# Half of w_out loaded at the end of the sample attention, and four smaller moves, in a one-core hybrid decoder layer

## The chip, the cores and the metric

The kernel runs on one core of one Trainium2 chip (trn2). The metric is the device time of one launch in microseconds; the kernel before has a median of 1500.03 us in 3 runs (1499.24 to 1502.81). All arithmetic that matters here is float32.

## What is computed

One layer for 1024 prompt tokens and 64 sample tokens (8 sequences of 8), width 1024. After a norm, one projection feeds a sparse softmax attention and a retention; the sample tokens' attention reads a paged cache of keys and values. Both results are joined, multiplied by w_out and added to the input. A router then gives each token two of 32 experts. Cut to what the change touches:

```python
mix = jnp.concatenate([att.reshape(b, t, ATT_W), ret], axis=-1).astype(out_dtype)
hp = hp + mix @ w_out                      # _merge: output projection, residual
u  = _rmsnorm(hp, ln2_g[l])
_, g_top = lax.top_k(softmax(u @ w_group), 1)        # one of 4 groups
e_val, e_idx = lax.top_k(softmax(el_g), TOP_EXPERTS) # two of its 8 experts
h = silu(u @ w_gate[e]) * (u @ w_up[e])
y = sum over the token's experts of combine * (h @ w_down[e])
out = hp + y
```

## The kernel before, in words

The program is a row of stages, each a block in which every engine has its own instruction list. A block ends with a barrier of all engines, and each group of semaphores that is given back (`stage_semaphores`, L68) adds a clear by GpSimd and another barrier. The stages are `first_norm_and_index`, `gate_and_scores`, `mixers`, `prompt_attention`, a small block of `load_constants` (L2224, here three copies on VectorE at L2256), `sample_attention`, `output_projection` and `experts`. The order inside a stage is written out by hand; an engine does its list in order and waits on semaphores.

- `first_norm_and_index`: per tile of 128 tokens, ScalarE squares, VectorE scales (`norm`), TensorE turns the tile, VectorE multiplies by the gain `g` (`take_turned`, L193). VectorE's first instruction waits for `g_loaded` (L181).
- `mixers` has two rooms `z` for the projected rows, which are the buffers `qk_s` and `va_s`. The three copies put the sample's queries, keys and values there, since the buffers that they come from are given up before the sample attention.
- `prompt_attention`: 32 units; VectorE adds bias and takes maxima once TensorE has the first scores (L1303).
- `sample_attention`: GpSimd gathers 64 pieces of keys and values into a ring of 12 slots (`s_ring`, L1379). SP, the queue of plain transfers, only loads bias rows at the start (L1368).
- `output_projection` (L1587): SP loads w_out in four quarters of 1 MB (`o_w`, L1640), x in two alternating rooms (`o_x`, L1645), the router's weights, and the first four experts' weights. TensorE multiplies the sample's 64 rows first (`project_sample`, L1664), in step with the four quarters, then the eight tiles (`project_half`, L1671), with `turn` (L1682), `logits` (L1696), `rank` and `enter` of the tile before in between. VectorE does per tile: `add` (L1842), `norm` (L1848 to L1851, which makes `o_xn`, stored by GpSimd at L1883), `find_places` of the tile before (it starts with the copy `o_ranks`, L1810, and ends with two `o_of_unit`, L1825), `take_turned` (L1766) and `choose` (from L1783). `LAST` is the ninth tile.
- `experts` (L1887): GpSimd gathers rows of `xn` into `e_xg` (L2003) in units of 128 rows, three units a round, eight rounds. Rows whose token number is out of bounds aren't written, so VectorE sets the three units of `e_xg` to zero first (L2211, semaphore `blank`). TensorE turns (L2072), multiplies (L2103, L2088); ScalarE copies the product to `e_y` (L2126); GpSimd copies the row numbers to `e_rows` (L2008) and scatters `e_y` (L2011). At the end each token's two rows are read back and added.

## Time and profile before

| | |
|---|---|
| median of 3 runs | 1500.03 us (1499.24 to 1502.81) |
| the profiled execution | 1496.7 us, span 1494.5 us |
| TensorE busy | 1346.8 us, 90% of the span |
| VectorE busy | 807.7 us, 54% |
| ScalarE busy | 492.9 us, 33% |
| GpSimd busy | 166.1 us, 11% |
| mean granted clock of TensorE | 0.953 |

In the rows, PE is TensorE, PEld its weight load, DVE VectorE, ACT ScalarE, POOL GpSimd, and SPq, POOLq, PEq the instruction queues. A time is in us from the start of the span, a mean or a min/median/max in ns. "<-" in brackets names what ended the idle time before a row. L74 is the barrier helper.

### The profile page before, as it was taken

What the parts mean: (1) busy time and instruction counts of PE and PEld (TensorE: products, weight loads), DVE (VectorE), ACT (ScalarE), POOL (GpSimd) and SP (SyncE); (2) the same over time, 40 slices, a digit from 0 to 9 for tenths busy, and PEclk for the clock granted to TensorE, in tenths of its full rate; (3) what the DMA queues carried; (4) which work ended last, traced back from release to release, by engine and by line L of the source; (5) the groups of instructions that cost most, each with busy time, mean ns of one, the idle gap of its engine ahead of it and who ended that gap; (6) DMA issues with size and microseconds to landing.
All of it is one profiled execution on the core that took longest, in us unless ns stands there. A gap on an engine that the chain in (4) does not pass through costs nothing. (4 is left out here: it accounts for less than half of the span.)

```text
span 1494.5 us, 23471 instructions
## 1 busy us (share of the span) xinstructions
PE 1346.8 (90%) x8829; PEld 696.5 (47%) x8829; DVE 807.7 (54%) x2192; ACT 492.9 (33%) x945; POOL 166.1 (11%) x220
## 2 busy tenths in 40 slices
PE   7899999999989999989995999889993999999970
PEld 5534455555554444446653776535552333333320
DVE  3344275788677789766774666426665311111106
ACT  3244234543556772256662333210001111111110
POOL 0110000000000000000004333000001133321110
PEclk9999998999999999999997999989996999999995
DMA  7346020001040000400008999676311699999939
GB/s 186 111 146 183 28 58 1 1 1 29 1 169 19 20 29 14 148 8 2 2 1 272 419 419 420 289 250 255 136 43 48 229 396 415 407 406 408 411 146 358
DMA packets 78075, 257.13 MB, mean 172 GB/s; under 512 B 31970, under 2 KB 33794, under 8 KB 57336
## 3 DMA queue, kind: packets, MB, share of 16 engines
q1 hardware_dynamic: 54144, 149.20, 27.6%
q0 software_dynamic: 20992, 98.85, 17.0%
q10 hardware_dynamic: 2848, 7.88, 1.4%
q8 instruction: 55, 0.90, 0.2%
q14 instruction: 36, 0.29, 0.1%
HBM read 235.64 MB, written 32.75 MB: 180 GB/s over the span
## 5 line engine op out<-in xcount | busy, mean ns | idle before, releaser
L677 PE MATMUL x_psZ<-w,uT 128*128 128x512 f32 (+1 forms) x960 | 366.2, 563 | 1.6 <-PEq L74 1.6
L677 PEld LDWEIGHTS x_psZ<-w,uT 128*128 128x128 f32 (+1 forms) x960 | 159.6, 184 | 180.8 <-issue 175.4
L2103 PE MATMUL e_psG<-e_wgu,e_xT 128*32 128x512 f32 x1536 | 171.3, 598 | 2.8 <-DVE e_xT L2156 1.6
L2165 DVE TENSOR_TENSOR e_h<-e_gate,e_psG 128x256 f32<-128x256 f32 x24 | 14.7, 613 | 234.4 <-ACT e_gate L2133 234.4
L1671 PE MATMUL o_ps<-o_w,k_mixT 128*128 128x512 f32 x256 | 116.1, 600 | 0.0
L1140 DVE TENSOR_SCALAR_CACHE_REDUCE x_junk<-sc,x_mid 128x384 bf16<-128x384 f32 (+3 forms) x128 | 109.2, 909 | 1.1
L2103 PEld LDWEIGHTS e_psG<-e_wgu,e_xT 128*32 128x32 f32 x1536 | 48.5, 110 | 108.4 <-issue 108.4
L2088 PE MATMUL e_psY<-e_wd,e_hT 128*32 128x512 f32 x768 | 87.4, 595 | 1.1 <-ACT e_hT L2139 1.1
L1396 PE MATMUL s_psK<-k_identity,s_ring 128*128 128x128 f32 x512 | 65.6, 284 | 17.3 <-DMA s_ring<-in_cache_k,k_quarter_id 17.0
L395 PE MATMUL x_psG<-uT,k_mixT 128*128 128x384 f32 (+1 forms) x192 | 72.7, 498 | 3.8 <-PEq L74 3.8
L1119 ACT ACTIVATE mask_s<-sc_s,x_nmid 64x2112 bf16<-64x2112 f32 x32 | 65.7, 2052 | 21.4 <-DVE x_nmid L1136 21.3
L1396 PEld LDWEIGHTS s_psK<-k_identity,s_ring 128*128 128x128 f32 x512 | 59.1, 147 | 23.8 <-DMA s_ring<-in_cache_k,k_quarter_id 22.2
L1475 ACT ACTIVATE s_kcT<-s_psK 128x512 f32<-128x512 f32 x64 | 37.3, 594 | 97.0 <-PE s_psK L1396 97.0
L1671 PEld LDWEIGHTS o_ps<-o_w,k_mixT 128*128 128x128 f32 x256 | 46.3, 190 | 47.9 <-issue 47.7
L660 POOL DMA_DIRECT2D out<-x_nat x9 | 5.0, 551 | 521.2 <-DVE x_nat L1009 521.2
L2133 ACT ACTIVATE e_gate<-e_psG 128x256 f32<-128x256 f32 x24 | 9.2, 385 | 158.0 <-PE e_psG L2103 158.0
L1119 ACT ACTIVATE mask_s<-sc,x_nmid 128x1024 bf16<-128x1024 f32 x64 | 59.8, 935 | 2.1
L2126 ACT ACTIVATE e_y<-e_psY 128x1024 f32<-128x1024 f32 x24 | 24.6, 1024 | 100.8 <-PE e_psY L2088 100.8
L1277 ACT ACTIVATE w<-a_psT 128x512 f32<-128x512 f32 (+3 forms) x96 | 43.3, 486 | 41.0 <-PE a_psT L1227 40.8
L1507 DVE COPY s_kcT<-s_psK 128x512 f32<-128x512 f32 x64 | 43.4, 689 | 23.4 <-PE s_psK L1396 23.3
L1303 DVE CUSTOM_DVE_ANT_0 uT<-a_psS,w 128x1024 f32<-128x1024 f32 (+7 forms) x64 | 48.3, 755 | 10.2 <-PE a_psS L1211 9.7
L1266 ACT ACTIVATE uT<-uT,a_neg 128x1024 f32<-128x1024 f32 (+7 forms) x64 | 49.5, 773 | 10.4 <-DVE a_neg L1306 10.2
(354 smaller groups left out, 1995.4 us busy)
## 6 DMA issues: line engine op xcount, KB each, us to landing
e_wgu<-in_w_gate SPq DMA_DIRECT2D x32, 1024.0 KB, 8.9
e_wgu<-in_w_up SPq DMA_DIRECT2D x32, 1024.0 KB, 13.0
e_wd<-in_w_down SPq DMA_DIRECT2D x32, 1024.0 KB, 13.8
w<-in_w_in SPq DMA_DIRECT2D x6, 2048.0 KB, 9.0
skew<-bias_rows SPq DMA_DIRECT2D x8, 576.0 KB
n_x<-in_x_prompt SPq DMA_DIRECT2D x8, 512.0 KB, 4.2
w<-skew SPq DMA_DIRECT2D x8, 512.0 KB, 5.7
o_w<-in_w_out SPq DMA_DIRECT2D x4, 1024.0 KB, 7.5
```

The source lines that it names most:

```text
L395: mm = nc.tensor.matmul(psG[q % 2][:, :width(t)], w[:, k, b * P:(b + 1) * P], A["uT"][:, k, t * P:t * P + width(t)], start=(k == 0), stop= ...
L677: mm = nc.tensor.matmul(psZ[u % 2][rows, :of.stop - of.start], A["uT"][:, k, cols_of(i)], w[:, c, k, of], start=(k == 0), stop=(k == KD - ...
L1119: nc.scalar.activation(junk_act[:n, :view(i).shape[1]], view(i), ACT.Sign, bias=nmid[:n, i:i + 1], accum_out=count[:n, i:i + 1]).then_inc( ...
L1140: nc.vector.tensor_scalar(junk[:, junk_at[j]:junk_at[j + 1]], view(i), mid[:, i:i + 1], None, ALU.is_ge, ALU.add, accum_out=count[:, i:i + ...
L1266: nc.scalar.activation(prob[:, u % 2, hh, :n], logit[:, hh, :n], ACT.Exp, bias=neg[:, hh:hh + 1], accum_out=total[:, u % 2, hh:hh + 1]).th ...
L1277: nc.scalar.activation(probT[:, u % 2, hh, b0:b0 + nb, :], psT[:, t % 2, :nb, :], ACT.Copy).then_inc(t_taken, 1)
L1303: nc.vector.tensor_tensor_reduce(logit[:, hh, :n], psS[hh][:, :n], T["bias"][:, h, off:off + n], 1.0, NEG, ALU.add, ALU.max, peak[:, hh:hh ...
L1396: mm = nc.tensor.transpose(psK[:, pr, r * P:(r + 1) * P], ring[:, slot, r, pair(pr)], A["identity"][:, :])
L1507: nc.vector.tensor_copy(kcT[:, c % 2, pr, :], psK[:, pr, :]).then_inc(k_taken[1], 1)
L1671: mm = nc.tensor.matmul(ps[:n, i % 2, half * 512:(half + 1) * 512], A["mix"](tile(i))[:, k, :], w[:, k, half * 512:(half + 1) * 512], star ...
L2088: mm = nc.tensor.matmul(psY[strip(s), c * 512:(c + 1) * 512], hT[:, slot, f, strip(s)], wd[:, slot_of(slot, s), f, c * 512:(c + 1) * 512], ...
L2103: mm = nc.tensor.matmul(psG[strip(s), v, :].rearrange("p (c f) -> p c f", c=2), xT[:, v, k, strip(s)], wgu[:, slot_of(v, s), :, k, :], sta ...
```

## The change

- The three copies move into `prompt_attention`, as VectorE's first instructions; the block between the attentions is gone. The copies go into one buffer `qkv_s`, which later also holds the sample's `h` rows.
- `w_head`, the first 512 rows of w_out, is a buffer of its own, loaded by SP in the sample attention, once the last gather of its ring has landed. `w_tail` is the other half, in two pieces, loaded where w_out was. The experts' stage uses `w_head` as `e_y` and `w_tail` as `e_xg`. x's even room is now the buffer of the sample's mask.
- The last tile's turned copy is taken before its norm, and its ranks are copied before both.
- GpSimd zeroes all of `w_tail` (4096 elements a partition) after the last tile's product, and VectorE's three memsets go.
- The two iotas come after the first and the second gather; the scatter's index copy comes before its wait for `y_taken`, and behind a wait for the scatter of the unit's round before.
- `g_loaded` is waited for at the first `take_turned`.

```diff
@@ first_norm_and_index, DVE
-            dve.wait_ge(g_loaded, 16)
...
                 dve.wait_ge(turned, i + 1)
+                if i == 0:
+                    dve.wait_ge(g_loaded, 16)
@@ prompt_attention, DVE
+            nc.vector.tensor_scalar(A["qaT_s"], A["att"](NT), 1.0, 0.0, ALU.mult, ALU.add).then_inc(sample_taken, 1)
+            nc.vector.tensor_scalar(A["kaT_s"], A["ka"](NT), 1.0, 0.0, ALU.mult, ALU.add).then_inc(sample_taken, 1)
+            nc.vector.tensor_scalar(A["va_s"][:NS, :], A["va"][:NS, NT, :], 1.0, 0.0, ALU.mult, ALU.add).then_inc(sample_taken, 1)
             for u, (i, pr) in enumerate(units):
@@ sample_attention, SP
+            last = len(loads) - 1
+            sp.wait_ge(slot_loaded[last % SLOTS_K], 16 * (last // SLOTS_K + 1))
+            sp.dma_start(A["w_head"][:, :, :], S["w_out"][:KD // 2 * P, :].rearrange("(k p) n -> p k n", p=P)).then_inc(A["w_head_loaded"], 16)
@@ output_projection, SP and PE
-            for q in range(KD // 2):
-                sp.dma_start(w[:, 2 * q:2 * q + 2, :], S["w_out"][2 * q * P:(2 * q + 2) * P, :].rearrange("(k p) n -> p k n", p=P)
-                             ).then_inc(w_loaded[q], 16)
+            for q in range(KD // 4):
+                of_q = S["w_out"][(KD // 2 + 2 * q) * P:(KD // 2 + 2 * q + 2) * P, :]
+                sp.dma_start(w_tail[:, 2 * q:2 * q + 2, :], of_q.rearrange("(k p) n -> p k n", p=P)).then_inc(w_loaded[q], 16)
...
-                    if k % 2 == 0:
-                        pe.wait_ge(w_loaded[k // 2], 16)
+                    if k == 0:
+                        pe.wait_ge(A["w_head_loaded"], 16)
+                    if k >= KD // 2 and k % 2 == 0:
+                        pe.wait_ge(w_loaded[(k - KD // 2) // 2], 16)
@@ output_projection, DVE
-            for i in range(TILES):
+            for i in range(LAST):
                 add(i)
                 norm(i)
...
-                if i >= 1 and i < LAST:
+                if i >= 1:
+                    take_rank(i - 1)
                     find_places(i - 1)
-                if i < LAST:
-                    take_turned(i)
-                    choose(i)
+                take_turned(i)
+                choose(i)
+            add(LAST)
+            take_rank(LAST - 1)
+            take_turned(LAST)
+            norm(LAST)
             find_places(LAST - 1)
-            take_turned(LAST)
             choose(LAST)
+            take_rank(LAST)
             find_places(LAST)
@@ output_projection, GpSimd
+            pool.wait_ge(y_ready, TILES)
+            nc.gpsimd.memset(w_tail[:, :, :], 0.0).then_inc(blank, 1)
+            pool.wait_ge(blank, 1)
             pool.wait_ge(xn_stored[0], 16 * ((TILES + 1) // 2))
@@ experts, GpSimd
-                if isinstance(n, int) and n < UNITS:
-                    pool.wait_ge(blank, n + 1)
...
-            def scatter(v, column, n):
-                pool.wait_ge(y_taken, n + 1)
+            def scatter(v, column, n, stored_before):
+                if not (isinstance(n, int) and n < UNITS):
+                    pool.wait_ge(y_stored[v], stored_before)
                 nc.gpsimd.tensor_copy(rows[:, v:v + 1], M["place"][:, column]).then_inc(rows_ready, 1)
                 pool.wait_ge(rows_ready, n + 1)
+                pool.wait_ge(y_taken, n + 1)
@@ experts, DVE
-            for v in range(UNITS):
-                V.memset(xg[:, v, :], 0.0).then_inc(blank, 1)
@@ build
-            load_constants(nc, "l4_", [], [(A["qaT_s"], A["att"](NT), 1.0, 0.0), (A["kaT_s"], A["ka"](NT), 1.0, 0.0),
-                                    (A["va_s"][:NS, :], A["va"][:NS, NT, :], 1.0, 0.0)])
```

In `choose` the first of two independent products no longer waits before the second.

The order of VectorE (DVE) at the last tile, before:

```order
L1842 TENSOR_TENSOR k_mixT<-o_ps,o_x 128x1024
L1848 TENSOR_SCALAR o_rstd<-o_ms 128x1
L1850 RECIPROCAL o_rstd<-o_rms 128x1
L1851 TENSOR_SCALAR o_xn<-k_mixT,o_rstd 128x128x8
L1810 COPY o_ranks<-lg_ps 128x32
L1812 TENSOR_TENSOR o_prod<-r_pick,o_ranks 128x64
...
L1825 TENSOR_SCALAR o_of_unit<-k_expert_id,o_unit,o_value 128x24 x2
L1766 TENSOR_TENSOR o_uT<-o_psT,k_ln_gT 128x1024
L1783 TENSOR_SCALAR o_lgs<-lg_ps,o_rstd 128x36
```

and with the change:

```order
L1861 TENSOR_TENSOR k_mixT<-o_ps,mask_s 128x1024
L1824 COPY o_ranks<-lg_ps 128x32
L1781 TENSOR_TENSOR o_uT<-o_psT,k_ln_gT 128x1024
L1867 TENSOR_SCALAR o_rstd<-o_ms 128x1
L1869 RECIPROCAL o_rstd<-o_rms 128x1
L1870 TENSOR_SCALAR o_xn<-k_mixT,o_rstd 128x128x8
L1831 TENSOR_TENSOR o_prod<-r_pick,o_ranks 128x64
...
L1844 TENSOR_SCALAR o_of_unit<-k_expert_id,o_unit,o_value 128x24 x2
L1798 TENSOR_SCALAR o_lgs<-lg_ps,o_rstd 128x36
```

The turned copy `o_uT`, on which TensorE's logits wait, moved from behind `o_of_unit` to ahead of the norm.

GpSimd (POOL) from the last stores of `o_xn` into the experts' stage, before:

```order
L1883 DMA xn_rows<-o_xn 128x1024 x8
L1601 UNCONDITIONAL_BRANCH
L73 ISA
L1991 UNCONDITIONAL_BRANCH
L2049 ISA
L2049 IOTA e_tok 128x9 x2
L2003 DMA e_xg<-xn_rows,m_token 128x1024 x4
```

and with the change:

```order
L1906 DMA xn_rows<-o_xn 128x1024 x8
L1911 MEMSET w_tail 128x4096
L1611 UNCONDITIONAL_BRANCH
L73 ISA
L2020 UNCONDITIONAL_BRANCH
L2030 DMA w_tail<-xn_rows,m_token 128x1024
L2057 ISA
L2057 IOTA e_tok 128x9
L2030 DMA w_tail<-xn_rows,m_token 128x1024
L2057 IOTA e_tok 128x9
L2030 DMA w_tail<-xn_rows,m_token 128x1024 x2
```

A memset of 4096 elements came in behind the stores, and the first gather now stands ahead of the iotas.

## Rows read from the trace of the kernel before

**Rows 1.** Busy us by engine in stretches, granted clock, DMA share, GB/s
```profile
core 0: us, PE busy (x) PEld busy (x) DVE busy (x) ACT busy (x) POOL busy (x), PEclk, DMA share, GB/s
972.00:978.00 6.00, 0.00 (x0) 0.00 (x0) 1.25 (x8) 0.00 (x0) 0.70 (x2) 0.64 0.66 219
978.00:981.00 3.00, 2.78 (x8) 0.77 (x8) 0.00 (x0) 0.00 (x0) 0.00 (x0) 0.50 1.02 415
1060.00:1120.00 60.00, 60.00 (x228) 33.15 (x227) 39.24 (x136) 4.13 (x10) 2.14 (x4) 1.00 0.17 60
```
**Rows 2.** Timeline between the attentions: start, us, engine, line, instruction, idle before
```profile
785.98 0.29 DVE L2256 TENSOR_SCALAR qk_s<-k_mixT 128x256 f32<-128x256 f32 x1 [1.18 <-PEq L74]
...
788.24 0.31 DVE L1491 MEMSET s_qd<- 128x128 f32 x2 [1.44 <-PEq L74]
788.85 1.01 POOL L1379 DMA_INDIRECT s_ring<-in_cache_k,k_quarter_id  x1 [153.74 <-POOLq L74]
```
**Rows 3.** Timeline, start of the output projection
```profile
973.12 0.07 DVE L1832 MEMSET o_before<- 128x16 uint32 x1 [0.96 <-PEq L74]
...
978.22 8.21 PE L1664 MATMUL o_ps<-o_w,k_mixT 128*64 128x512 f32 x24 [6.49 <-DMA o_w<-in_w_out]
...
981.05 0.19 PEld L1664 LDWEIGHTS o_ps<-o_w,k_mixT 128*64 128x64 f32 x2 [0.83 <-DMA o_w<-in_w_out]
...
987.38 1.94 PE L1664 MATMUL o_ps<-o_w,k_mixT 128*64 128x512 f32 x8 [0.95 <-DMA o_w<-in_w_out]
...
989.25 7.13 PE L1671 MATMUL o_ps<-o_w,k_mixT 128*128 128x512 f32 x16
```
**Rows 4.** Timeline at the last tile of the output projection
```profile
1126.44 1.16 PE L1682 MATMUL o_psT<-k_identity,k_mixT 128*128 128x128 f32 x8 [1.25 <-DVE k_mixT L1842]
...
1127.61 0.15 DVE L1848 TENSOR_SCALAR o_rstd<-o_ms 128x1 f32<-128x1 f32 x1 [1.22 <-ACT o_xn L1753]
...
1128.23 1.35 DVE L1851 TENSOR_SCALAR o_xn<-k_mixT,o_rstd 128x1024 f32<-128x1024 f32 x1
1129.35 0.24 DVE L1810 COPY o_ranks<-lg_ps 128x32 f32<-128x32 f32 x1
...
1129.87 0.53 POOL L1883 DMA_DIRECT2D xn_rows<-o_xn  x1 [16.40 <-DVE o_xn L1851]
...
1131.68 0.63 DVE L1825 TENSOR_SCALAR o_of_unit<-k_expert_id,o_unit,o_value 128x24 f32<-128x24 f32 x2
...
1137.29 0.26 DVE L1783 TENSOR_SCALAR o_lgs<-lg_ps,o_rstd 128x36 f32<-128x36 f32 x1 [3.72 <-PE lg_ps L1696]
```
**Rows 5.** Timeline, start of the experts
```profile
1148.74 0.91 DVE L2211 MEMSET e_xg<- 128x1024 f32 x1 [1.37 <-PEq L74]
...
1150.99 1.09 POOL L2003 DMA_INDIRECT e_xg<-xn_rows,m_token  x1 [2.19 <-POOLq L1998]
```
**Rows 6.** Timeline, the last scatter
```profile
1450.87 1.02 ACT L2126 ACTIVATE e_y<-e_psY 128x1024 f32<-128x1024 f32 x1 [3.92 <-PE e_psY L2088]
...
1453.10 0.98 POOL L2011 DMA_INDIRECT y_rows<-e_y,e_rows  x1 [0.86 <-POOL e_rows L2008]
```
**Rows 7.** Timeline, VectorE's first instruction of the prompt attention
```profile
645.01 1.23 DVE L1303 CUSTOM_DVE_ANT_0 uT<-a_psS,w 128x1024 f32<-128x1024 f32 x1 [8.13 <-PE a_psS L1211]
```
**Rows 8.** The ring's tile, 930 to 972 us: ns min/median/max, first and last start
```profile
L1379 POOL DMA_INDIRECT s_ring<-in_cache_v,k_quarter_id x3: 939/939/939, 930.2 to 935.1; - x3
...
DMA to landing us min/median/max: 27.8/27.9/28.0
```
**Rows 9.** One line (790 to 792 us), timeline, and groups by form (busy, mean ns)
```profile
L1498 DVE COPY s_qd<-qk_s x2: 178/265/352, 790.8 to 791.2; 64x32 f32<-64x32 f32 x2
...
790.16 0.98 POOL L1379 DMA_INDIRECT s_ring<-in_cache_k,k_quarter_id  x1 [0.31 <-issue]
...
L2043 POOL TENSOR_SCALAR e_second<-m_place 128x18 uint32<-128x18 uint32 x1 | 0.3, 317 | 0.1
L1877 POOL MEMSET o_nobody<- 128x18 uint32 x1 | 0.1, 115 | 37.0 <-POOLq L74 37.0
...
L2455 POOL MEMSET const-float32-0.0<- 128x1 f32 x1 | 0.1, 99 | 0.2 <-issue 0.2
```

More of the change, by code:

```diff
@@ L590, in mixers @@
         by_pair = lambda piece: piece.rearrange("p (a t) -> p a t", a=PAIRS)
[L591 removed]
+        z = [X["qkv_s"][:, :D - W], A["va_s"]]
         nat = sb("nat", [P, 2, W])
@@ L1603, in output_projection @@
         sem = stage_semaphores(nc, ctx, "o_")
-        w = sb("w", [P, KD, D])
+        w_tail = A["w_tail"]
+        w = lambda k, of: (A["w_head"][:, k, of] if k < KD // 2 else w_tail[:, k - KD // 2, of])
         wr = sb("wr", [P, KD, NR])
-        x = sb("x", [P, 2, D])
+        x_1 = sb("x", [P, D])
+        x = lambda i: (x_1 if i % 2 else A["x_room"])[:rows(i), :D]
         h = lambda i: M["h"](tile(i))[:rows(i), :]
@@ L1628, in output_projection @@
         both_ready, rank_ready, placed, listed, total_ready = (sem(n) for n in ("both_ready", "rank_ready", "placed", "listed", "total_ready"))
-        w_loaded = [sem(f"w{q}_loaded") for q in range(KD // 2)]
+        w_loaded = [sem(f"w{q}_loaded") for q in range(KD // 4)]
         wr_loaded, y_ready, h_ready = sem("wr_loaded"), sem("y_ready"), sem("h_ready")
@@ L1644, in _ @@
                     sp.wait_ge(h_ready, i - 1)
-                sp.dma_start(x[:rows(i), i % 2, :], S["x_rows"](tile(i))).then_inc(x_loaded[i % 2], 16)
+                sp.dma_start(x(i), S["x_rows"](tile(i))).then_inc(x_loaded[i % 2], 16)
                 if i == 1:
@@ L1670, in project_half @@
                 for k in ks:
-                    mm = nc.tensor.matmul(ps[:n, i % 2, half * 512:(half + 1) * 512], A["mix"](tile(i))[:, k, :], w[:, k, half * 512:(half + 1) * 512],
+                    mm = nc.tensor.matmul(ps[:n, i % 2, half * 512:(half + 1) * 512], A["mix"](tile(i))[:, k, :], w(k, slice(half * 512, (half + 1) * 512)),
                                           start=(k == 0), stop=(k == KD - 1))
@@ L1803, in choose, with take_rank @@
                 link(V.tensor_tensor(R["second_gap"][:n, tile(i):tile(i) + 1], peaks[:n, 2:3], peaks[:n, 1:2], ALU.subtract))
+            def take_rank(i):
+                dve.wait_ge(rank_ready, i + 1)
+                V.tensor_copy(ranks[:rows(i), :], rank_ps(i)).then_inc(rank_taken, 1)
             def find_places(i):
                 n = rows(i)
-                dve.wait_ge(rank_ready, i + 1)
                 r = R["rank"][:n, :, tile(i)]
-                V.tensor_copy(ranks[:n, :], rank_ps(i)).then_inc(rank_taken, 1)
                 dve.wait_ge(rank_taken, i + 1)
@@ L1841, in add @@
                 for group, of in column_groups(tile(i), D):
-                    ins = nc.vector.tensor_tensor(h(i)[:, of], ps[group, i % 2, of], x[:rows(i), i % 2, of], ALU.add)
+                    ins = nc.vector.tensor_tensor(h(i)[:, of], ps[group, i % 2, of], x(i)[:, of], ALU.add)
                 ins.then_inc(h_ready, 1)
@@ L1919, in experts @@
         hT = sb("hT", [P, UNITS, K2, P])
-        y = sb("y", [P, UNITS, D])
+        y = A["w_head"][:, :UNITS, :]
         psX = ctx.enter_context(nc.psum_tensor("e_psX", [P, 2, 4, P], F32))
@@ L2046, in overflow @@
                     pool.wait_ge(second_ready, 2)
-            for c in range(2):
-                nc.gpsimd.iota(tok[:, c, :], [[P, TILES]], base=c * TOK, channel_multiplier=1).then_inc(tok_ready, 1)
             last = rounds(pool, body, unrolled=5, between=overflow)
@@ L2056, in _ @@
             for v in range(UNITS):
-                scatter(v, bass.ds(last * UNITS + v, 1), last * UNITS + v)
+                scatter(v, bass.ds(last * UNITS + v, 1), last * UNITS + v, last * 16)
             for v in range(UNITS):
@@ L2354, in build @@
         bc = lambda ap, n: ap.to_broadcast([P, n])
-        sample = top.enter_context(ExitStack())
-        X["junk_act"] = sb(sample, "mask_s", [P, NK], BF16)
+        X["junk_act"] = sb(top, "mask_s", [P, NK], BF16)
         A["mask_s"] = X["mask_s"] = X["junk_act"][:NS, :]
-        A["qk_s"] = sb(sample, "qk_s", [P, 2, PAIRS, NS])
-        A["qaT_s"], A["kaT_s"] = A["qk_s"][:, 0, :, :], A["qk_s"][:, 1, :, :]
-        A["va_s"] = sb(sample, "va_s", [P, W])
+        A["x_room"] = X["junk_act"][:, :].bitcast(F32)
+        X["qkv_s"] = sb(top, "qkv_s", [P, D])
+        A["qaT_s"], A["kaT_s"] = (X["qkv_s"][:, j * PAIRS * NS:(j + 1) * PAIRS * NS].rearrange("p (a t) -> p a t", a=PAIRS) for j in range(2))
+        A["va_s"] = X["qkv_s"][:, D - W:]
         with ExitStack() as early:
```

61 lines of the change are left out of this document (18 added, 43 removed).

## Prediction

> **What bounds the kernel now.** I first read busy time by stretch. From 1060 to 1120 us TensorE is busy 60.00 of 60 us with a granted clock of 1.00, so the body of the output projection is TensorE-bound and nothing that only shortens VectorE's work there counts [rows 1]. From 972 to 978 TensorE does nothing, its clock falls from 1.00 (mean 0.64), and from 978 to 981 it works at 0.50, which is 1.2 GHz [rows 1]. So the change can only act at the joints between stages. I read these in order of time, in the timeline, asking at each what ends the idle time of the engine that goes on last.
>
> Joint 1, prompt attention to sample attention: VectorE idles 1.18 us, the three copies of the extra block run from 785.98, it idles 1.44 us again, and the next block starts at 788.24 [rows 2]. Joint 2, sample attention to output projection: the block starts at about 973.1, but TensorE waits for the first quarter of w_out until 978.22, for the second until 981.05 and for the last until 987.38; tile work starts at 989.25 [rows 3]. Joint 3 is the routing of the last tile: a chain on VectorE [rows 4]. Joint 4: the experts' first gather begins 2.25 us after VectorE's first memset [rows 5]. After it TensorE's chain runs to the end with small gaps, so a shift of joint 4 reaches the end. Joint 5 is the last scatter [rows 6].
>
> **Joint 1: a block less.** Gone are 1.18 us (block end and two releases), the copies (785.98 to 788.24 - 1.44 = 786.80) and 1.44 us (block end and two releases), 3.44 us together. One block end with three releases stays. A block end with one release costs 0.96 [rows 3] and with two 1.18 to 1.44 [rows 2], so with three I take 1.7 (1.4 to 1.9). Gain **1.75** (1.5 to 2.0). The copies are the first work of VectorE in prompt attention. There it idled 8.13 us before its first instruction [rows 7]; under 1 us of copies lies inside. If that cover were gone they would cost some 0.8.
>
> **Joint 2: half of w_out ahead.** SP issues the 2 MB when the last value gather has landed: issued at 935.1 and 27.9 us to landing gives 963.0 [rows 8]. Two quarters landed 981.05 - 973.1 = 8 us after issue [rows 3], so w_head lands at about 971, ahead of the block at 973.1. No gather is left to be slowed. The remaining two quarters are then the first in their queue and land where the first two did, at 978.2 and 981.05. The last quarter of the sample's projection took 989.25 - 987.38 = 1.87 us at full clock, and would take about twice that at 0.50. From 973.2: two quarters at full clock to 976.9, a wait to 978.2, the third to 980.1, the last from 981.05 to 982.9. If the clock is at 0.50 for part of it, the end is 983.4 to 985. I take 983.1 for 989.25: **6.1** (4.2 to 6.4). x and the router weights queue behind 2 MB in place of 4 and come earlier by as much, so the shift holds through the TensorE-bound tiles. The move of x's even half to another room costs nothing: same bytes, same issue.
>
> **Joint 3: the last tile.** Now the order on VectorE is add (until TensorE's transposes at 1126.44), norm (1127.61 to 1129.58), ranks, find_places to 1132.3, then the turned tile, and TensorE's logits make VectorE wait until 1137.29 [rows 4]. The transposes take 1.16 us, to 1127.60. New order: add ends 1126.42, ranks to 1126.7, turned tile 1127.65 to 1128.9, norm 1.97 us to 1130.9, find_places without its copy 2.7 us to 1133.6. The logits are long ready, and choose starts at 1133.65: 3.64 earlier. The link dropped in choose is worth below 0.1.
>
> Against that stands GpSimd's memset of w_tail. It waits for the last tile's product, which is there before the add, but is queued behind the store of xn, issued 0.3 us after the norm and taking 0.53 [rows 4]: start at about 1131.8. Its duration isn't in the trace. Bounds: the memsets of 1 and of 18 elements took 99 and 115 ns, 0.94 ns for each further element [rows 9], which makes 4096 elements 4.0 us; the tensor_scalar of 18 elements took 317 ns, at most 17.6 ns each, 72 us. I take the low end, since it is the same operation: to 1135.8 or a little before.
>
> Does it hold up VectorE? The copies s_qd<-qk_s, small fp32 instructions from SBUF to SBUF, took 352 and 178 ns at 790.79; the first ended at 790.79 + 0.35 = 791.14, which is where GpSimd's gather of 790.16 + 0.98 ended [rows 9]. So the trace shows one such instruction waiting for GpSimd's to end. In find_places only the two of_unit tensor_scalar are of that kind; they move from 1131.68 by the same 1.33 us as the step's start, to 1133.0 [rows 4]. They would stand until 1135.8, take their 0.63, and choose starts at 1136.45 in place of 1137.29. So joint 3 is worth **0.9** with the hold-up and 3.6 without. I take the hold-up, since the one row that can tell shows it. The Trainium skill, SBUF — State Buffer, section "Who interferes with whom", speaks against the change here: VectorE instructions in a two-port mode (copy and tensor_scalar in SBUF) and GpSimd share a port pair as an exclusive lock for a whole instruction. By that rule the gain of this joint is 0.9, without it 3.6. The Trainium skill, GPSIMD Engine Reference, section 4.1 (Engine selection), calls one-input work there roughly line-rate, some 3.4 us for this memset at its 1.2 GHz (an estimate); the sum would be 0.6 better.
>
> **Joint 4: no memset ahead of the gather.** Now VectorE's memset starts at 1148.74, and the gather that waits for it (and for two iotas) runs from 1150.99 [rows 5]. In the sample block GpSimd's first gather ran 0.61 after VectorE's first instruction (788.85 against 788.24 [rows 2]). So it starts at about 1149.2: **1.8** (1.2 to 2.2). The iotas now lie between gathers 1 and 3, which nobody needs before TensorE's first product is through.
>
> **Joint 5: the scatter's index copy ahead.** Now y is copied out by 1450.87 + 1.02 = 1451.89 and the scatter runs at 1453.10; between lie the index copy and 0.86 idle behind it [rows 6]. With the copy done while TensorE works, I leave some 0.3. **0.9** (0.35 to 1.05). The added wait on y_stored is for a scatter a whole round older; behind it on GpSimd are only the same scatter and the next gather. In earlier rounds nobody waits for a scatter.
>
> **The start.** Moving g_loaded's wait lets VectorE's first instruction run earlier, but the first turned tile is taken behind the second tile's norm, which hangs on x's second tile. **0**, with 0 to 0.5.
>
> **Sum.** 1.75 + 6.1 + 0.9 + 1.8 + 0.9 = 11.45 us off. The profiled execution took 1496.7 (span 1494.5), 0.2% below the median of 1500.03; differences carry over, so 1500.03 - 11.45 = **1488.6**.
>
> **Rivals.**
> 1. GpSimd's memset holds nobody up. For it: a single copy is thin evidence, and the of_unit instructions have 24 elements and pointers. Then 2.7 more: 1485.9. Chance 0.32.
> 2. The early half comes too late or the clock works against it: w_head landing after 973.1 (the margin is some 2 us), or TensorE at 0.50 through the sample's projection. For it: TensorE did work at 0.50 from 978. Against: it idles only about 1.4 us at this joint now. Joint 2 falls to about 3.5, 2.6 less: 1491.2. Chance 0.13.
> 3. The change doesn't do what it says: w_head isn't early since it waits for the last gather and then shares the queues. At worst it lands with the old first quarter, joint 2 is worth 1, and 1493.7 results. The DMA engines are almost idle after the last gather, so 0.03.
> 4. Slower: GpSimd's memset runs near the tensor_scalar's rate and holds VectorE's of_unit until it ends. With duration T, VectorE goes on at 1131.8 + T instead of 1133.0. Joint 3 is then 3.6 - (T - 1.2), and the whole gain 14.15 - (T - 1.2): gone at T = 15.35 us, 3.7 ns per element. At half the upper bound, T = 36, the time is 1520.7. The memset rows speak against it. Chance 0.02.
> The forecast itself has 0.5.
>
> **How the numbers follow.** A measurement of this kernel can tell 0.3% (4.5 us) from no change. Forecast and rivals 1 to 3 all lie below 1495.5, save for the ends of rival 3 and noise: faster 0.95, same 0.03, slower 0.02. The forecast's terms at their good ends (2.0, 6.4, 0.9, 2.2, 1.05, and 0.5 at the start) give 1487.0, at their bad ends (1.5, 4.2, 0.9, 1.2, 0.35) 1491.9. Rival 1 at its good ends is 1484.3, and rival 2 lies at 1491.2. With 0.2 left out beyond both ends (the far ends of rivals 2 to 4, and noise) the range is 1484.3 to 1491.9.
>
> **What would show it right or wrong.** No block of three copies between the attentions, and the sample block's first memset about 1.7 us after prompt attention's last copy. TensorE's first product of the projection within 0.3 us of the block's start, and the first full tile 9.8 us after it, not 16.1. On VectorE, of_unit of the last but one tile long (over 1 us in place of 0.30), ending with GpSimd's memset: if it is 0.30, rival 1. The memset's row at about 4 us. First gather 0.6 us into the experts' block. The forecast is wrong if the projection's tiles show new idle time on TensorE, or if the sum of the joints doesn't arrive at the end because a weight transfer of the experts becomes the wait.

## The result and the profile after

| | kernel before | changed kernel |
|---|---|---|
| first measurement, median (runs) | 1500.56 us (4; 1499.24 to 1502.81) | 1490.14 us (4; 1487.72 to 1492.32) |
| ratio, 95% interval | | 0.9946 (0.9923 to 0.9970): 8.1 us less (4.5 to 11.6) |
| second measurement, median (runs) | 1500.09 us (17; 1493.61 to 1504.37) | 1490.28 us (6; 1485.84 to 1491.49) |
| ratio, 95% interval | | 0.9929 (0.9904 to 0.9955): 10.7 us less |
| profiled execution, time (span) | 1496.7 (1494.5) us | 1492.32 (1490.5) us |

The forecast was 1488.6, 11.45 us less. The first ratio gives 1500.03 x 0.9946 = 1491.93, just past the slow end of the range (1484.3 to 1491.9); the medians of the same runs differ by more, 10.4 us. The intervals of both measurements hold the forecast. Over all runs of this study the means are 1499.3 (51 runs of before in three later sets) and 1489.8 (10 runs of the change): **9.5 us less**, with a standard error of 0.8. So some 2 us of the forecast did not arrive, and in the two profiled executions only 1494.5 - 1490.5 = 4.0 did. Where did the rest go? I set the starts of the same instructions side by side, stage by stage. The rows of the changed kernel's timeline, in order of time:

The start, TensorE's matmuls (start, us, engine, line, instruction, idle time before and what ended it):
```profile
8.29 1.97 PE L233 MATMUL n_psX<-k_identity,n_xn 128*128 128x128 f32 x8 [8.29 <-DVE n_xn L190]
12.77 1.97 PE L233 MATMUL n_psX<-k_identity,n_xn 128*128 128x128 f32 x8 [2.51 <-DVE n_xn L190]
14.52 5.93 PE L244 MATMUL n_psZ<-kaF,uT 128*128 128x324 f32 x16
20.29 1.04 PE L233 MATMUL n_psX<-k_identity,n_xn 128*128 128x128 f32 x8
```
In the kernel before the first of these rows began at 10.52, the product took 4.53 us from 14.66, and the fourth row began at 19.02. The first tile is turned 2.2 us earlier now, TensorE then stands for 2.51 us, and the sixteen matmuls behind take 5.93. Taken one by one, the first six of them start 0.54 us apart and the last ten 0.27; in the kernel before all sixteen start 0.27 apart. A factor of two is the ratio of TensorE's two clock levels, so I read the slow ones as run at 1.2 GHz. The granted clock can't confirm it: its record begins at 17.35 us in this profile, and the views print 1.00 for what lies ahead of it.

Prompt attention and joint 1, VectorE and GpSimd:
```profile
642.86 0.29 DVE L1297 TENSOR_SCALAR qkv_s<-k_mixT 128x256 f32<-128x256 f32 x1 [3.21 <-PEq L74]
...
647.77 1.23 DVE L1309 CUSTOM_DVE_ANT_0 uT<-a_psS,w 128x1024 f32<-128x1024 f32 x1 [4.09 <-PE a_psS L1212]
...
789.23 0.31 DVE L1501 MEMSET s_qd<- 128x128 f32 x2 [1.68 <-PEq L74]
789.83 1.00 POOL L1389 DMA_INDIRECT s_ring<-in_cache_k,k_quarter_id  x1 [151.97 <-POOLq L74]
```
The copies lie in idle time: VectorE still waits 4.09 us behind them, where it waited 8.13 in all [rows 7]. Between the attentions VectorE idles 1.68 us, where 3.44 lay [rows 2]. The three copies behind the last tile's work are gone.

Sample attention's tail and joint 2:
```profile
963.71 0.40 SPq L1378 DMA_DIRECT2D w_head<-in_w_out  x1
...
977.04 0.39 DVE L1548 COPY k_mixT<-s_psV 64x32 f32<-64x32 f32 x2 [0.57 <-PE s_psV L1452]
978.31 0.91 SPq L1654 DMA_DIRECT2D w_tail<-in_w_out  x2
...
978.36 6.10 PE L1679 MATMUL o_ps<-w_head,k_mixT 128*64 128x512 f32 x16 [1.35 <-PEq L74]
...
986.77 1.94 PE L1679 MATMUL o_ps<-w_tail,k_mixT 128*64 128x512 f32 x8 [0.59 <-DMA w_tail<-in_w_out]
...
988.63 1.55 PE L1686 MATMUL o_ps<-w_head,k_mixT 128*128 128x512 f32 x3
```
TensorE begins with the block, on w_head, at 1.2 GHz (granted clock 0.50 from 978 to 981, as in the kernel before [rows 1]), and the first full tile comes 988.63 - 978.39 = 10.2 us after the block's start, not 16.1 [rows 3]. But the block itself starts 5.3 us later than before (973.12), and the stretches say why (busy time per engine, granted clock, DMA share, GB/s):
```profile
955.00:960.00 5.00, 3.40 (x61) 1.82 (x61) 2.18 (x11) 2.15 (x2) 0.00 (x0) 0.94 0.92 382
960.00:977.00 17.00, 13.01 (x154) 8.93 (x152) 3.40 (x6) 0.00 (x0) 0.00 (x0) 0.50 0.39 141
```
The same view of the kernel before:
```profile
955.00:960.00 5.00, 2.88 (x58) 1.73 (x54) 2.49 (x11) 2.15 (x2) 0.00 (x0) 1.00 0.90 370
960.00:972.00 12.00, 8.28 (x150) 5.96 (x150) 3.18 (x8) 0.00 (x0) 0.00 (x0) 0.86 0.04 14
```
The last sums of values ran at 1.2 GHz from 960 us to the end of the block in this execution, and mostly at 2.4 GHz in that of before. The block took 4.3 us more. The prediction had no term for it.

The last tile, joint 3:
```profile
1124.49 1.23 DVE L1861 TENSOR_TENSOR k_mixT<-o_ps,mask_s 128x1024 f32<-128x1024 f32 x1
...
1130.89 3.53 POOL L1911 MEMSET w_tail<- 128x4096 f32 x1
1131.04 0.20 DVE L1837 TENSOR_REDUCE o_unit<-o_past 128x2 f32<-128x48 f32 x1
1131.28 0.16 DVE L1838 SCALAR_TENSOR_TENSOR o_place<-o_unit,o_at 128x2 f32<-128x2 f32 x1
1131.47 0.42 DVE L1841 TENSOR_TENSOR o_at_place<-o_place_id,o_place 128x256 f32<-128x256 f32 x1
1131.93 2.86 DVE L1844 TENSOR_SCALAR o_of_unit<-k_expert_id,o_unit,o_value 128x24 f32<-128x24 f32 x2
1134.83 0.26 DVE L1798 TENSOR_SCALAR o_lgs<-lg_ps,o_rstd 128x36 f32<-128x36 f32 x1
```
Three VectorE instructions run at their usual length inside GpSimd's memset, and the two of_unit, 0.63 us in the kernel before, take 2.86: until the memset ends at 1134.42, and 0.4 beyond. The choice begins 10.34 us after the last add, where it was 12.13: the add of before began at 1125.16, the choice at 1137.29 [rows 4].

Joints 4 and 5:
```profile
1145.87 1.28 ACT L2169 ACT_TABLE_LOAD   x1 [17.39 <-PEq L74]
1146.81 1.07 POOL L2030 DMA_INDIRECT w_tail<-xn_rows,m_token  x1 [12.39 <-POOLq L2025]
...
1446.33 1.02 ACT L2155 ACTIVATE w_head<-e_psY 128x1024 f32<-128x1024 f32 x1 [3.92 <-PE e_psY L2117]
...
1448.20 0.98 POOL L2040 DMA_INDIRECT y_rows<-w_head,e_rows  x1 [4.02 <-ACT w_head L2155]
```
The first gather comes 0.94 us after ScalarE's first instruction of the block; in the kernel before that one stood at 1148.46 and the gather at 1150.99 [rows 5], 2.53 later. The last scatter comes 1448.20 - 1447.35 = 0.85 behind the last copy of y, where it was 1.21 [rows 6].

By stage, in us between the starts of the same instructions (of the last copy and the scatter: y's copy start to scatter start):

| stretch | before | changed | difference |
|---|---|---|---|
| start to the gate's first matmul | 65.88 | 67.13 | +1.25 |
| gate's stage, and the mixers to prompt attention's first score | 574.22 | 575.72 | +1.50 |
| prompt attention and joint 1 | 148.14 | 146.38 | -1.76 |
| sample attention, first memset to last copy | 183.53 | 187.81 | +4.28 |
| last copy to the first full tile (joint 2) | 17.48 | 11.59 | -5.89 |
| full tiles to the last add | 135.91 | 135.86 | -0.05 |
| last add to the first gather (joints 3 and 4) | 25.83 | 22.32 | -3.51 |
| first gather to y's last copy | 299.88 | 299.52 | -0.36 |
| y's last copy to the last scatter (joint 5) | 2.23 | 1.87 | -0.36 |
| last scatter to the end | 41.40 | 42.30 | +0.90 |
| sum | 1494.5 | 1490.5 | -4.0 |

The joints gave 11.5 us, as forecast (11.45). They were met by a later start, by the clock in the sample attention, and by stretches that differ between any two executions: over the fourteen profiles of this study the stretch of the second row took 571.8 to 575.9 us, and that of the last between 41.2 and 42.8. Of the second row's +1.50, 0.75 lies in the gate's stage, where the granted clock from 60 to 75 us was 0.77 on average, and 0.89 before.

### The profile page after: what moved, and what is told of

Same layout as the page of the kernel before. It is cut to its first block and busy times, and to the rows that moved or that the text cites. A ratio compares the mean times of both kernels' runs of the same rounds, so it can differ in the third digit from the quotient of the medians.

```text
span 1490.5 us, 23448 instructions
## 1 busy us (share of the span) xinstructions
PE 1352.0 (91%) x8829; PEld 699.5 (47%) x8829; DVE 805.9 (54%) x2189; ACT 493.0 (33%) x945; POOL 169.8 (11%) x221
## 5 line engine op out<-in xcount | busy, mean ns | idle before, releaser
L1686 PE MATMUL o_ps<-w_head,k_mixT 128*128 128x512 f32 x128 | 60.3, 603 | 0.0
L1686 PE MATMUL o_ps<-w_tail,k_mixT 128*128 128x512 f32 x128 | 58.1, 597 | 0.0
L2155 ACT ACTIVATE w_head<-e_psY 128x1024 f32<-128x1024 f32 x24 | 24.6, 1025 | 100.8 <-PE e_psY L2117 100.8
L1267 ACT ACTIVATE uT<-uT,a_neg 128x1024 f32<-128x1024 f32 (+7 forms) x64 | 49.5, 773 | 10.4 <-DVE a_neg L1312 10.2
## 6 DMA issues: line engine op xcount, KB each, us to landing
e_wgu<-in_w_up SPq DMA_DIRECT2D x32, 1024.0 KB, 13.5
```

Of the source, the lines that this page charges most:

```text
L1267: nc.scalar.activation(prob[:, u % 2, hh, :n], logit[:, hh, :n], ACT.Exp, bias=neg[:, hh:hh + 1], accum_out=total[:, u % 2, hh:hh + 1]).th ...
L1686: mm = nc.tensor.matmul(ps[:n, i % 2, half * 512:(half + 1) * 512], A["mix"](tile(i))[:, k, :], w(k, slice(half * 512, (half + 1) * 512)), ...
```

## Experiments

Two theories. **A**: the joints are worth what they measured; of what is missing, the early first tile takes a part each time, and the half clock in the tail is drawn by each execution. **B**: the transfer of w_head during the tail slows it each time, so joint 2 pays most of itself back. Beside them, what held of_unit was to be shown.

**again**: the changed kernel once more.

> The changed kernel once more, for the other runs of this call to stand beside. Theory A (the joints gave what was forecast, and TensorE's clock took some of it back: at the start by the early first tile, and in the sample attention's tail by chance, since its low stretches fall where they fall in an execution): the first product of the start takes 5.9 us again and the gate's stage begins at 67.1 us again, but the tail of the sample attention, from 960 us on, need not run at 0.50 again; where it runs at 1.00 the span is some 4 us shorter, 1486. Theory B (the transfer of w_head during the tail slows TensorE or its clock each time): 0.50 from 960 to 977 us again and a span of 1490. Time beside the kernel before: 0.992 to 0.996.

Measured: 1490.28 us, first product 5.75 us, gate's stage at 67.14, and the tail at 0.50 again (sample attention 187.10 us). By the times B was so far as good as A. But the order of events speaks against it already: in the changed kernel's first profile the granted clock was 1.00 from 957 to 959 us and 0.61 from 959 to 961, and w_head was issued at 963.71 only. Here too it fell (0.56 from 959 to 961) before w_head was issued, at 963.42.

**wait_back**: the start alone undone.
```diff
             link = Chain(dve, dve_done)
+            dve.wait_ge(g_loaded, 16)
...
-                if i == 0:
-                    dve.wait_ge(g_loaded, 16)
```

> VectorE waits for g at its start again, all else as changed. Theory A (an early lone first tile, then a gap, keeps TensorE at its low clock longer): first transposes at 10.5 us in place of 8.3, the first product 4.5 us in place of 5.9, the gate's stage begins at 65.9 us in place of 67.1, and the time is 1.2 to 2.0 us less than the changed kernel's. Rival (the later start of the gate's stage comes from something else, such as the loads' order): first product 5.9 again, time unchanged.

Measured: 1488.91 us (1482.15 to 1491.26), ratio 0.9919 (0.9889 to 0.9948). First transposes at 10.42, first product 4.70 us, gate's stage at 66.00. The stage went as theory A says; the median moved by 1.4, inside the noise. The tail was at 0.54 to 966 and at 0.89 to 972: neither the one nor the other.

**w_together**: joint 2 alone undone.
```diff
-            last = len(loads) - 1
-            sp.wait_ge(slot_loaded[last % SLOTS_K], 16 * (last // SLOTS_K + 1))
-            sp.dma_start(A["w_head"][:, :, :], S["w_out"][:KD // 2 * P, :].rearrange("(k p) n -> p k n", p=P)).then_inc(A["w_head_loaded"], 16)
...
-            for q in range(KD // 4):
-                of_q = S["w_out"][(KD // 2 + 2 * q) * P:(KD // 2 + 2 * q + 2) * P, :]
-                sp.dma_start(w_tail[:, 2 * q:2 * q + 2, :], of_q.rearrange("(k p) n -> p k n", p=P)).then_inc(w_loaded[q], 16)
+            for q in range(KD // 2):
+                of_q = S["w_out"][2 * q * P:(2 * q + 2) * P, :]
+                part = A["w_head"] if q < KD // 4 else w_tail
+                sp.dma_start(part[:, 2 * (q % 2):2 * (q % 2) + 2, :], of_q.rearrange("(k p) n -> p k n", p=P)).then_inc(w_loaded[q], 16)
...
-                    if k == 0:
-                        pe.wait_ge(A["w_head_loaded"], 16)
-                    if k >= KD // 2 and k % 2 == 0:
-                        pe.wait_ge(w_loaded[(k - KD // 2) // 2], 16)
+                    if k % 2 == 0:
+                        pe.wait_ge(w_loaded[k // 2], 16)
```

> All four quarters of w_out are issued at the start of the output projection, as in the kernel before, into the same two tensors; all else as changed. This is joint 2 alone. Theory A: the first full tile is issued 16.1 us after the block's start in place of 10.2, the time is 5.9 us more than the changed kernel's, and the sample attention's tail is at 1.00 or at 0.50 as it falls. Theory B (w_head's transfer costs the tail 4.3 us): the tail is at 1.00 beyond 965 us and the time is only some 1.6 us more than the changed kernel's.

Measured: 1495.31 us (12 runs), ratio 0.9969 (0.9950 to 0.9988), 5.0 more than the changed kernel beside it. TensorE and the stretches:
```profile
981.34 5.46 PE L1675 MATMUL o_ps<-w_head,k_mixT 128*64 128x512 f32 x16 [6.30 <-DMA w_head<-in_w_out]
...
990.85 2.75 PE L1675 MATMUL o_ps<-w_tail,k_mixT 128*64 128x512 f32 x8 [1.93 <-DMA w_tail<-in_w_out]
993.54 1.22 PE L1682 MATMUL o_ps<-w_head,k_mixT 128*128 128x512 f32 x1
```
```profile
955.00:960.00 5.00, 2.88 (x58) 1.73 (x54) 2.49 (x11) 2.15 (x2) 0.00 (x0) 1.00 0.88 360
960.00:975.00 15.00, 11.55 (x150) 7.91 (x150) 2.96 (x6) 0.00 (x0) 0.00 (x0) 0.54 0.04 15
```
DMA share 0.04: no w_head is on its way, and the tail is at half clock all the same. **Theory B falls**: by this row, by the time, and by the clock's fall ahead of w_head's issue.

**act_zero**: ScalarE zeroes the three units in place of GpSimd.
```diff
+            act.wait_ge(y_ready, TILES)
+            nc.scalar.activation(w_tail[:, :3, :], w_tail[:, :3, :], ACT.Copy, scale=0.0).then_inc(blank, 1)
+            act.wait_ge(blank, 1)
...
-            pool.wait_ge(y_ready, TILES)
-            nc.gpsimd.memset(w_tail[:, :, :], 0.0).then_inc(blank, 1)
-            pool.wait_ge(blank, 1)
```

> ScalarE zeroes the three units of w_tail that the experts gather into (a copy with scale 0, some 3 us), behind its last root of the last tile; GpSimd zeroes nothing. Theory A (VectorE's of_unit stood until GpSimd's memset ended): the two of_unit instructions take 0.63 us together in place of 2.86, the choice of the last tile begins 2.2 us earlier after the last add, 8.1 us in place of 10.3, and the time is 2.2 us less than the changed kernel's. Rival (what holds of_unit is something else, such as TensorE reading or a semaphore): 2.86 again, time unchanged.

Measured: 1488.55 us (1481.76 to 1489.64), ratio 0.9909 (0.9881 to 0.9937), 1.7 less than the changed kernel in the median and 2.8 in the mean. The last tile:
```profile
1123.37 1.22 DVE L1864 TENSOR_TENSOR k_mixT<-o_ps,mask_s 128x1024 f32<-128x1024 f32 x1
...
1127.27 2.75 ACT L1772 ACTIVATE w_tail<-w_tail 128x3072 f32<-128x3072 f32 x1
...
1130.83 0.63 DVE L1847 TENSOR_SCALAR o_of_unit<-k_expert_id,o_unit,o_value 128x24 f32<-128x24 f32 x2
1131.49 0.25 DVE L1801 TENSOR_SCALAR o_lgs<-lg_ps,o_rstd 128x36 f32<-128x36 f32 x1
```
of_unit is back at 0.63 and the choice begins 8.12 us after the add: 2.2 gained, as written down.

**pool_twice**: GpSimd's memset issued a second time behind the first.
```diff
             nc.gpsimd.memset(w_tail[:, :, :], 0.0).then_inc(blank, 1)
             pool.wait_ge(blank, 1)
+            nc.gpsimd.memset(w_tail[:, :, :], 0.0).then_inc(blank, 1)
+            pool.wait_ge(blank, 2)
```

> The changed kernel with GpSimd's memset of w_tail issued twice, one behind the other. Theory A (VectorE's tensor_scalar stands while GpSimd's memset runs, and other instructions don't): two memsets of 3.5 us; of_unit's two instructions of the last but one tile stand until the first ends, or until the second ends if the lock isn't given up between them: 2.9 or 6.4 us in all, the choice begins 10.3 or 13.9 us after the last add. If the second memset holds a further tensor_scalar (those of the choice), they show it. Rival (no hold-up by GpSimd): as the changed kernel, 10.3, with 2.9 for another reason.

Measured, VectorE and GpSimd:
```profile
1123.76 3.53 POOL L1911 MEMSET w_tail<- 128x4096 f32 x1
...
1124.80 6.10 DVE L1844 TENSOR_SCALAR o_of_unit<-k_expert_id,o_unit,o_value 128x24 f32<-128x24 f32 x2
1127.35 3.51 POOL L1913 MEMSET w_tail<- 128x4096 f32 x1
1130.93 0.26 DVE L1798 TENSOR_SCALAR o_lgs<-lg_ps,o_rstd 128x36 f32<-128x36 f32 x1
```
The two memsets end at 1127.29 and 1130.86. The first of_unit, begun inside the first memset, ends with it at 1127.33, and the second of_unit runs from 1127.37 to 1130.90, through the second memset: the choice begins 13.56 us after the last add (1117.37). The hold-up is GpSimd's memset and nothing else, and it grew by 3.2 us with 3.5 us of memset. One time: 1488.63.

**start_only**: the kernel before with the wait for g moved, the reverse of wait_back's diff.

> The kernel before with one line moved: VectorE waits for g at the first turned tile, not at its start. Theory (the early lone tile puts TensorE's rise to 2.4 GHz later): first transposes at 8.3 to 8.7 us in place of 10.5, the first product over 5.0 us in place of 4.5, the gate's stage begins at 66.3 to 67.2 us in place of 65.9, and the time is 0.4 to 1.3 us more than before's, which no median can show. Rival (it needs the other parts of the change, such as the new places in memory): gate's stage at 65.9 us. As a second profile of an otherwise unchanged kernel before it also shows whether the sample attention's tail runs at 1.00 there each time: if its tail is at 0.50 from 962 us on, the half clock there is no work of the change, and its last copy comes 186 to 188 us after the block's first instruction in place of 183.5.

Measured: 1499.11 us (12 runs), ratio 1.0007 (0.9985 to 1.0029). First transposes at 8.33, first product 5.45 us, gate's stage at 66.62, the mixers' at 183.75 (182.51 in the kernel before). So the one moved line does it, and the median can't show it (the interval holds both no cost and 4 us). The sample attention took 182.27 us here, at 1.00 from 966 on. Over all profiles of this study the mixers begin at 183.96 us on average in the nine kernels with the early first tile (183.2 to 185.4), and at 182.94 in the five without (182.5 to 183.5): **the start costs 1.0 us**. At the gate's stage the same averages are 66.78 and 66.12, so 0.7 of it is there already. The two groups overlap: both and fill, which have the late first tile, began the gate's stage at 66.38 and 66.44, later than two of the nine.

**both**: wait_back's and act_zero's diffs together.

> The changed kernel with both repairs: VectorE waits for g at its start, and ScalarE zeroes w_tail in place of GpSimd. Theory A: gate's stage at 65.9 to 66.0 us; the last tile's choice 8.1 us after the last add; 3.2 us less than the changed kernel, 1487.0, ratio to the kernel before 0.990 to 0.991. Rival (what is gained at the last tile is given back at the experts' first gather or by the clock): the first gather is not 2.2 us nearer to the last add than in the changed kernel (22.3 us), and the time is within 1 us of the run with the wait alone put back.

Measured: 1487.54 us (1483.03 to 1490.15), ratio 0.9913 (0.9886 to 0.9939). The last add to the first gather is 20.12 us, 2.2 less than in the changed kernel, so nothing is given back there; the gate's stage began at 66.38, later than expected (first product 5.16 us). In this execution the tail was at 1.00 and the sample attention took 182.44 us, with the same w_head transfer in it.

**fill**: both, and idle work for TensorE.
```diff
+            def fill(count):
+                for r in range(count):
+                    nc.tensor.transpose(psK[:, 0, r % 4 * P:(r % 4 + 1) * P], A["identity"][:, :], A["identity"][:, :])
...
+                if s == 4 * DB:
+                    fill(10)
...
+                if b == DB:
+                    fill(4)
```

> Both repairs, and TensorE is given idle work in the sample attention's tail: 10 transposes of the identity before it waits for the last exponentials, and 4 before each of the last sums of values, into a PSUM bank whose keys are all scored; nothing reads them. Theory (the tail's half clock comes from TensorE's idle gaps while it waits for ScalarE and VectorE): granted clock 1.00 from 960 us to the block's end, the last copy 182 to 184 us after the block's first instruction in place of 184.4 to 187.8, TensorE at 1.00 in the first products of the projection, and 3 to 5 us less than both repairs alone: 1482 to 1484. Rival (the clock falls for another reason, or the idle work delays the chain by as much): 0.50 in the tail again, or the last copy no earlier, time 1487 or more.

Measured: 1481.64 us (1478.79 to 1483.89), ratio 0.9871 (0.9845 to 0.9896). The tail (compare 5.00 us with 2.88 busy above):
```profile
955.00:960.00 5.00, 4.10 (x72) 3.18 (x68) 2.72 (x11) 2.15 (x2) 0.00 (x0) 1.00 0.84 344
960.00:971.00 11.00, 8.27 (x162) 6.26 (x162) 3.06 (x8) 0.00 (x0) 0.00 (x0) 1.00 0.55 207
```
In the tail it is as the theory said (the last copy came 182.12 us after the block's first instruction). Its other point failed: in the first products of the projection TensorE was at 0.50 all the same, from 972 to 975 us. And 5.9 us against both is more than one tail can give on average, so the idle work was also tried by itself, on both kernels.

**before_fill** and **after_fill**: fill's diff alone, on the kernel before and on the changed one.

> The kernel before with the idle transposes in the sample attention's tail and nothing else. Theory (in the kernel before too the tail runs at half clock in many executions, and the idle work keeps it at 1.00): 1.00 in the tail, some 5 us less than the kernel before, 1495, ratio 0.996 to 0.998, and a narrower spread. Rival (the half clock came with the change): the tail is at 1.00 anyway and the time stays at 1500.

> The changed kernel with the idle transposes and nothing else. Beside the kernel before with the same idle work it shows the change without the tail's clock. Theory A (the joints are worth 11.4 us and the early first tile costs 0.7): 10 to 11 us less than that one, 1484.5, ratio to the plain kernel before 0.989. Rival (the shortfall is in the joints themselves): 8 us less, 1487.

Measured: before_fill 1498.52 us (12 runs, 1492.12 to 1500.60), ratio 0.9989 (0.9973 to 1.0004); after_fill 1488.08 (1485.71 to 1488.85), ratio 0.9926 (0.9905 to 0.9947). Both tails were at 1.00 from 955 us to the block's end, the sample attention took 183.29 and 183.83 us. The expected 5 us on the kernel before did not come: 0.6 in the median, 1.4 in the mean. So both absolute times that were expected, 1495 and 1484.5, were missed by some 3.5 us. After_fill lies 2.2 under the changed kernel (1.8 in the mean, with a standard error of 1.0), fill 5.9 under both. What the idle work is worth is then perhaps 2 us, with fill's own median probably lucky; its interval doesn't reach that of the changed kernel, 0.9904 to 0.9955. With the tail's clock at 1.00 in the profile of either side the change is worth 1498.52 - 1488.08 = **10.4 us** in the medians and 9.9 in the means, with a standard error of 0.8. The joints' 11.4 less the start's 1.0 is 10.4 too; the agreement is no closer than that error.

**memset_back**: joint 4 alone undone.
```diff
-            pool.wait_ge(y_ready, TILES)
-            nc.gpsimd.memset(w_tail[:, :, :], 0.0).then_inc(blank, 1)
-            pool.wait_ge(blank, 1)
...
             def gather(v, column, n):
+                if isinstance(n, int) and n < UNITS:
+                    pool.wait_ge(blank_e, n + 1)
...
+            for v in range(UNITS):
+                V.memset(xg[:, v, :], 0.0).then_inc(blank_e, 1)
             take_tokens(0, 0)
```

> Joint 4 alone undone: VectorE zeroes the three units at the experts' start again and the gathers wait for it, and GpSimd zeroes nothing at the projection's end. Theory: the first gather comes 2.5 us after ScalarE's table load in place of 0.94 (1.6 us for joint 4, under the 1.8 forecast); of_unit takes 0.63 and the choice begins 8.1 us after the last add. So the distance from the last add to the first gather, 22.3 us in the changed kernel, is 21.7: moving the zeroing to GpSimd gained 1.6 at joint 4 and gave 2.2 back at joint 3, a loss of 0.6 as it was placed. Rival (GpSimd's first gather comes late for its own reasons): 0.94 again.

Measured, start of the experts (ScalarE's table load stood at 1144.30):
```profile
1145.65 0.91 DVE L2239 MEMSET w_tail<- 128x1024 f32 x1 [0.16 <-issue]
...
1146.50 1.07 POOL L2029 DMA_INDIRECT w_tail<-xn_rows,m_token  x1 [14.94 <-POOLq L2024]
```
The gather comes 2.20 us after the table load, not 2.5: of joint 4's 1.6, the zeroing is 1.26, and the other 0.33, still gained here, is left for the iotas' move. From the last add to the first gather it is 21.31 us, 1.0 less than in the changed kernel. **Zeroing on GpSimd, where the change put it, lost more at joint 3 than it gained at joint 4**; on ScalarE the same stretch is 20.08. One time: 1491.47.

**copy_after**: joint 5 alone undone (wait for y, then index copy).
```diff
+                pool.wait_ge(y_taken, n + 1)
                 nc.gpsimd.tensor_copy(rows[:, v:v + 1], M["place"][:, column]).then_inc(rows_ready, 1)
                 pool.wait_ge(rows_ready, n + 1)
-                pool.wait_ge(y_taken, n + 1)
```

> Joint 5 alone undone: the index copy of a scatter stands behind the wait for y again. Theory (of the 1.21 us between the last copy of y and the scatter the copy itself was 0.36, and 0.85 lie between the last wait and the transfer whatever stands before): 1.2 in place of 0.85. Rival (the copy is hidden by that 0.85): 0.85 to 0.9.

Measured:
```profile
1436.57 1.02 ACT L2155 ACTIVATE w_head<-e_psY 128x1024 f32<-128x1024 f32 x1 [3.92 <-PE e_psY L2117]
1437.75 0.18 POOL L2037 COPY e_rows<-m_place 128x1 uint32 x1 [3.18 <-ACT w_head L2155]
1438.79 0.98 POOL L2040 DMA_INDIRECT y_rows<-w_head,e_rows  x1 [0.86 <-POOL e_rows L2037]
```
1438.79 - 1437.59 = 1.20, as expected. The time between GpSimd's last wait and the transfer is the same with either order: 0.86 behind the index copy here and in the kernel before, 0.85 behind ScalarE's last copy of y in the changed one. This execution had its tail at 1.00 too and took 1483.37 us.

## Why the prediction was right or wrong

**The step that failed is the start**: "0, with 0 to 0.5" put a gain or nothing where the runs show a cost, 0.7 us at the gate's stage and 1.0 at the mixers. With it the forecast would have been 1489.6. Among the joints two terms were mis-sized, joint 3 (1.8 for 0.9) and joint 5 (0.36 for 0.9). And the range was added up from the ends of the terms, with no width for what differs between executions, though the four runs of the change alone lie 4.6 us apart and the interval of their gain is 4.5 to 11.6. Of the shortfall in the first ratio, 11.45 - 8.1 = 3.35 us, the start explains 1.0; the rest lies inside that interval, and its cause stays open.

- **Joint 1**: 1.76 for 1.75, by the joint's own rows (idle 1.68 us for 3.44). The copies cost nothing, as said. That the whole stretch of the table shows the same number is luck: it took 148.1, 149.1 and 148.1 us in the three profiles with the old block and 146.4 to 147.6 in the eleven without, 1.3 less on average.
- **Joint 2**: 5.9 for 6.1 from the block's start. Over all profiles the last copy to the first full tile is 17.0 to 19.3 us in the four with w_out whole and 10.8 to 13.5 in the ten with the early half; the averages are 18.1 and 11.8. w_head was not waited for in the changed kernel's profile, so rival 2's first half didn't occur. Its second half did in part: the granted clock was 0.50 from 978 to 981 us, 0.61 to 984 and 1.00 behind, much as in the kernel before. It cost little, since the wait for w_tail's last quarter (landed about 986.7) ended last anyway.
- **Joint 3**: 1.8 for 0.9. The hold-up was right, though one copy's row was thin evidence for it (rival 1 falls, by pool_twice and act_zero; rival 4 too, with 3.53 us far under its 15.35). The term was mis-sized by 0.9: the memset began 0.24 earlier after the add than I had it, took 3.53 and not 4.0, and only one of the two of_unit was left behind it, not both (0.24). Without the hold-up it is 4.0, by act_zero, not 3.6. The Trainium skill, SBUF — State Buffer, section "Who interferes with whom", had this: a VectorE tensor_scalar in a two-port mode and a GpSimd instruction exclude each other for a whole instruction, while a tensor_tensor stands only against GpSimd's reads, and a reduction never. This case's rows agree in one direction: the first of_unit ended 0.04 us behind the memset, and o_at_place and o_unit ran at 0.42 and 0.20 inside it. No row shows VectorE holding up GpSimd, or tells the mode in which of_unit ran. The Trainium skill, GPSIMD Engine Reference, section 4.1 (Engine selection), calls one-input work roughly line-rate on GpSimd, from which the prediction worked out 3.4 us for the memset (an estimate); the 3.53 measured is nearer to that than to my 4.0 from small memsets.
- **Joint 4**: 1.6 for 1.8.
- **Joint 5**: 0.36 for 0.9. The mis-sized step is "I leave some 0.3": I took 0.86 us behind the index copy for something that the copy's order removes. It is the time from GpSimd's last wait to its transfer, and stays with either order (copy_after).
- **The start**: "0, with 0 to 0.5" gain. It has the wrong sign: a cost of 1.0 (start_only and wait_back, each with one line moved, and the averages of nine and five profiles). I asked only whether the early tile helps and found that it waits for the second tile's norm; I did not ask how fast TensorE works on when one tile's work comes alone and then nothing. The row of before to ask it of is TensorE's first product at the start, which the prediction didn't read.
- **The sum**: 11.4 by the traces for 11.45, less 1.0 at the start: 10.4, and the runs give 9.5 with a standard error of 0.8. That the joints' sum came out to a tenth is luck: joint 3's 0.9 too little was made up by 0.5 too much at joint 5 and 0.2 each at joints 2 and 4. The point forecast was some 2 us too good, one of which is the start; the other is about as large as that error.
- **The tail's clock** had no term and no rival. From profile to profile the sample attention takes 181.4 to 187.8 us, mainly by the clock in its last 17 us: the same code of that block (in the changed kernel, and in seven with an edit elsewhere or in w_out's loading) had it at 0.50 nearly throughout in five of nine profiles (186.2 to 187.8 us) and at 1.00 in three (181.4 to 182.4). That is a spread wide beside the terms I was summing, and one pair of profiles (4.0 us) reads it as part of the change. The kernel before by itself spreads over 10.8 to 14.6 us in a set of 17 runs.

Open: whether the change makes the slow tail more frequent. Five of nine profiles against none of two of kernels with the old block is too few to tell. The mean granted clock over the runs, 0.951 in 10 and 0.950 in 51, speaks against it. Also open is how much of the 5.9 us between both and fill would stay over more runs. A shorter way from GpSimd's last wait to the scatter was not tried.

The best version is fill: 1481.64 us, ratio to the kernel before 0.9871, against 0.9929 for the changed kernel, measured beside other runs of the kernel before. The results of the idle transposes are read by nobody.

## What to carry to other kernels

A stage's joint can be priced from the timeline of before: three of five came within 0.2 us here, and the other two were off by 0.9 and 0.5. Each instruction added on GpSimd wants checking against VectorE's tensor_scalar beside it; here an engine with nothing left to do (ScalarE) was the better place for a zeroing. An engine made to start earlier gains nothing if the next work is no earlier, and TensorE lost by it here, since more of its next matmuls ran at half the rate. Before a few us are read from two profiles, compare the stages in between which the change doesn't touch.

## What the runs showed of the hardware

- An early start made TensorE slower: with one tile's transposes at 8.2 to 8.6 and nothing from about 10.3 until 12.8 us, the first product took 5.05 to 6.50 us, with the first transposes at 10.3 to 10.5 it took 4.53 to 5.38.
- In one and the same block TensorE's granted clock over the last 17 us was 0.50 to 0.58 in some executions and 1.00 in others, and the block took 186.2 to 187.8 us with the one and 181.4 to 182.4 with the other. With 10 and 4 x 4 transposes in its gaps it was 1.00 in each of three profiles (182.1 to 183.8 us), where three of eleven profiles without them had it; that the transposes keep it there is likely, and three profiles don't prove it. Six runs of the changed kernel spread over 3.1 us with them (1485.71 to 1488.85) and 5.7 without (1485.84 to 1491.49), too few to call it narrower.
- Two memsets of GpSimd back to back, 0.06 us apart, let one VectorE tensor_scalar end between them, and the next, 0.30 us long by itself, took 3.53.
